# Moving four tokens in turn instead of two in the feature-major panels of a three-block transformer step

## The edit

The 67 F panels get a constant of their own for the number of token groups read in turn: 4, where the number was 2. The moved tokens come as 0, 64, 128, 192, 1, 65, ...; the bank is written contiguously as before and holds groups of four; VectorE's evictions of these banks read every fourth word in four runs of 64. The three helpers (`by_halves`, `two_halves`, `row_halves`) serve the F panels alone. The other panels keep their pairs.

```diff
+TURNS = 4
...
         def by_halves(ap):
 
-            return ap.rearrange("p a (h b) -> p a h b", h=2)
+            return ap.rearrange("p a (h b) -> p a h b", h=TURNS)
 
         def two_halves(b):
 
-            return bank[b][:, :].rearrange("p (a b h) -> p a h b", a=2, h=2)
+            return bank[b][:, :].rearrange("p (a b h) -> p a h b", a=2, h=TURNS)
 
         def row_halves(k):
 
-            return ROWS[k].rearrange("p (a h b) -> p a h b", a=1, h=2).to_broadcast([P, 2, 2, P])
+            return ROWS[k].rearrange("p (a h b) -> p a h b", a=1, h=TURNS).to_broadcast([P, 2, TURNS, T // TURNS])
...
                         for m, (x, w) in enumerate(((xh, 0), (xl, 0), (xh, 1))):
-                            mm = pe.matmul(bank[b][:, c * 256:c * 256 + 256].rearrange("p (b h) -> p b h", h=2), wv[w][:, k, c * P:(c + 1) * P],
-                                           x[:, k, :].rearrange("p (h b) -> p b h", h=2),
+                            mm = pe.matmul(bank[b][:, c * 256:c * 256 + 256].rearrange("p (b h) -> p b h", h=TURNS), wv[w][:, k, c * P:(c + 1) * P],
+                                           x[:, k, :].rearrange("p (h b) -> p b h", h=TURNS),
```

## The computation

```python
def conv_glu_ffn(h, w_up, conv_w, conv_b, w_down):
    u = h @ w_up
    u = lax.conv_general_dilated(u, conv_w[:, None, :], ...) + conv_b
    gate, up = jnp.split(u, 2, axis=-1)
    return (jax.nn.silu(gate) * up) @ w_down
...
h = h + mixer_ab(hn, ...)
h = h + conv_glu_ffn(rmsnorm(h, ffn_norm[i]), ffn_up[i], ...)
gate = jax.nn.sigmoid(rmsnorm(h, ple_norm[i]) @ ple_gate[i])
```

## Where the time went without the edit

| | |
|---|---|
| median of three runs | 949.35 us (947.13 to 950.6) |
| span of the profiled execution | 946.5 us |
| its mean granted TensorE clock | 0.997 of full speed |
| TensorE matmul busy | 930.6 us (98%) |
| TensorE weight load busy | 858.0 us (91%) |
| VectorE busy | 670.5 us (71%) |
| ScalarE busy | 574.0 us (61%) |
| DMA, mean over the span | 183 GB/s |

### Profiler output for the unedited kernel

The page is one execution under the profiler, slowest core; times in us unless marked ns, Lnnn a source line. Parts: engine busy times, 40 slices in busy tenths (PEclk is TensorE's granted clock), DMA queues, the critical chain, the costliest instruction groups (busy, mean ns, idle before and its releaser), DMA issues.

```text
span 946.5 us, 15442 instructions
## 1 busy us (share of the span) xinstructions
PE 930.6 (98%) x6186; PEld 858.0 (91%) x6186; DVE 670.5 (71%) x950; ACT 574.0 (61%) x807; POOL 141.6 (15%) x129
## 2 busy tenths in 40 slices
PE   8999999999999999999999999999999999999997
PEld 8988889999988888788999998888988999988886
DVE  5796578898964677787798986457664576874654
ACT  6957757666644676785766665357564566454443
POOL 5202203333320000000134341001000000000010
PEclk9999999999999999999999999999999999999999
DMA  9654267776576555336776755556645554555551
GB/s 297 224 181 146 75 179 191 192 207 184 212 248 242 181 185 178 134 96 172 205 204 184 206 194 203 197 178 218 223 134 179 178 178 134 179 196 204 200 176 48
DMA packets 159511, 173.66 MB, mean 183 GB/s; under 512 B 4110, under 2 KB 120320, under 8 KB 159440
## 3 DMA queue, kind: packets, MB, share of 16 engines
q1 hardware_dynamic: 157104, 167.00, 55.7%
q0 software_dynamic: 2160, 5.41, 1.7%
q10 hardware_dynamic: 176, 0.27, 0.1%
HBM read 171.59 MB, written 1.07 MB: 182 GB/s over the span
## 4 chain that ended last, share of the span: by engine, by line
PE 84%; DVE 6%; ACT 5%; issue 3%; DMA 1%; POOL 1%; POOLq 0%; ACTq 0%; DVEq 0%
PE bank L936 30%; PE bank L911 29%; PE bank L969 16%; ACT w_hi L1284 2%; DVE w_lo L1627 2%; PE bank L957 2%; PE bank L999 1%; PE bank L1073 1%; DMA w_raw<-in_ab_w_in 1%; PE bank L1019 1%; DVE x_lo L1641 1%; ACT le L1402 1%; ACT L1402 0%; PE bank L1119 0%; DVE small L1945 0%
## 5 line engine op out<-in xcount | busy, mean ns | idle before, releaser
L1627 DVE TENSOR_TENSOR w_lo<-w_raw,w_hi 128x2048 fp32r<-128x2048 f32 x154 | 351.9, 2289 | 174.8 <-ACT w_hi L1284 174.5
L1284 ACT ACTIVATE w_hi<-w_raw 128x2048 fp32r<-128x2048 f32 x155 | 296.8, 1919 | 214.2 <-PE bank L936 91.8
L936 PE MATMUL bank<-x_hi,w_hi 128*128 128x256 f32 x720 | 200.2, 278 | 0.4 <-DVE w_lo L1633 0.2
L936 PE MATMUL bank<-x_lo,w_hi 128*128 128x256 f32 x720 | 198.0, 275 | 0.0
L936 PE MATMUL bank<-x_hi,w_lo 128*128 128x256 f32 x720 | 198.0, 275 | 0.0
L936 PEld LDWEIGHTS bank<-x_hi,w_hi 128*128 128x128 f32 x720 | 138.2, 192 | 1.9 <-DVE w_lo L1633 0.7
L936 PEld LDWEIGHTS bank<-x_lo,w_hi 128*128 128x128 f32 x720 | 138.2, 192 | 0.1
L936 PEld LDWEIGHTS bank<-x_hi,w_lo 128*128 128x128 f32 x720 | 138.2, 192 | 0.0
L911 PE MATMUL bank<-w_hi,x_hi 128*128 128x512 f32 x352 | 136.8, 389 | 1.4 <-DVE kaT L1790 1.0
L911 PE MATMUL bank<-w_lo,x_hi 128*128 128x512 f32 x352 | 134.0, 381 | 0.0
L911 PE MATMUL bank<-w_hi,x_lo 128*128 128x512 f32 x352 | 133.9, 380 | 0.0
(11 more groups left out here) (355 smaller groups left out, 1454.3 us busy)
## 6 DMA issues: line engine op xcount, KB each, us to landing
w_raw<-in_ffn_up SPq DMA_DIRECT2D x88, 512.0 KB, 5.1
w_raw<-in_w_in SPq DMA_DIRECT2D x35, 1024.0 KB, 5.2
w_raw<-in_ffn_down SPq DMA_DIRECT2D x22, 1024.0 KB, 4.9
w_raw<-in_ab_w_in SPq DMA_DIRECT2D x13, 1024.0 KB, 5.8
w_raw<-in_ple_gate SPq DMA_DIRECT2D x8, 1024.0 KB, 5.0
w_raw<-in_c_w_in SPq DMA_DIRECT2D x6, 1024.0 KB, 5.1
w_raw<-in_ab_w_out SPq DMA_DIRECT2D x4, 1024.0 KB, 5.1
w_raw<-in_w_mem_kv SPq DMA_DIRECT2D x4, 1024.0 KB, 5.5
```

The source lines that it names most:

```text
L936: mm = pe.matmul(bank[b][:, c * 256:c * 256 + 256].rearrange("p (b h) -> p b h", h=2), wv[w][:, k, c * P:(c + 1) * P], x[:, k, :].rearrang ...
L1284: act.activation(w_hi(n), raw[n % RAW][:, :], ACT.Copy).then_inc(*mark("weights_hi", ("hi", n)))
L1627: dve.tensor_tensor(w_lo(n), raw[n % RAW][:, :], plain(w_hi(n)), ALU.subtract).then_inc(*mark("weights_lo", ("lo", n)))
```

## Expected

TensorE was taken as the bound; no effect (0 us) was likeliest, gains of 6 or 16 us likelier than a 16 us loss, weighed as 1.4 us below before: 948 us, range 935 to 957.

## Timing with the edit

Change in run time: +9.2%.

The kernel after takes 1035.36 us (median of four runs, 1034.38 to 1036.19), against 949.66 for the kernel before in the same comparison: ratio 1.0918, 95% interval 1.0902 to 1.0934. It is slower by 86 us. The profiled execution has a span of 1032.6 us, at a mean granted TensorE clock of 0.998.

The account below looks back on a forecast made before the run.

Parts of the forecast that it names:

- TensorE is the bound in these panels: In the 67 panels, matmuls were said to follow each other every 111 to 112 ns without idle time.
- VectorE's evictions, with room to grow by over half, would not matter: Up stages: evictions take 692 ns; VectorE waits 0.57 us ahead of each of 42, so growth would go unnoticed by TensorE.
- About 5 ns of each matmul are not columns: 256-column matmuls in the 67 panels: 111 to 112 ns against 106.7 for columns, seemingly a cost per instruction.
- gain of 6 or 16 us: Over 3216 matmuls: 16 us if all 5 ns were reading, 6 us if falling to the wider matmuls' 3 ns.
- 3 ns at 512 columns: The 512-column matmuls, which keep pairs, were put at 216.5 ns against 213.3 for their columns.
- the order of the moved tokens should leave the pace alone: Matmuls of the 67 panels: if nothing of the 5 ns depends on the read pattern, 0 us.
- The strongest way to a slower kernel: Four places read in turn disturb the moved stream: 5 ns more per matmul, 16 us, 965 us; slower had 0.22.

## Review

### Why the prediction was wrong

The main cause: a 256-column matmul that reads its moved words from four places in turn starts every 140.0 ns, one that reads from two places every 111.7 ns, and TensorE, busy for 98% of the span before, had next to no idle time to take that up in any of the 3216 of them. 28.3 ns times 3216 is 91 us, and the busy time of these matmuls grew by 90.3 us (365.4 to 455.7). TensorE's idle time gave back 2.3 us (span less busy time: 15.9 us before, 13.6 after) and a group of 512-column matmuls 1.7 us (311.8 to 310.1). The span grew by 86.1 us, the launch from 949.66 to 1035.36 us.

- *TensorE is the bound in these panels.* Right. The loss went through to the end nearly in full, while VectorE and ScalarE did the same work (672.0 and 573.5 us busy, 670.5 and 574.0 before) and waited longer for it.
- *VectorE's evictions, with room to grow by over half, would not matter.* They did not: they take 692 ns with runs of 128 and with runs of 64, so the room was not put to the test. With the matmuls alone reading by fours, and the evictions as before, the kernel took 1036.2 us, as slow as the whole change.
- *About 5 ns of each matmul are not columns, and look like a cost per instruction.* Not shown. No read order tried was faster than 111.7 ns, not even one that reads each of 64 words four times, so there was no gain of 6 or 16 us to be had from any of them. But the same working gave 3 ns at 512 columns, where a fixed cost per instruction would be 5 again. Also, the 216.5 ns of those matmuls does not come out of the starts it was read from, 0.86 us for four or 215 ns; a piece of the chain before, 276 of them in 59.77 us, gives 216.6.
- *So the order of the moved tokens should leave the pace alone.* This is the step that failed. The rows before showed one read order, pairs, running near its columns, and I took that for a matmul that does not depend on its read order. It showed only that this order is fast enough. Kernels that gave each up panel a read order of its own measured, for a matmul, 114 ns for words in order, 112 for pairs (two places in turn), 135 to 140 for fours (four places) at most distances, 221 for eights and 229 for every second word: the reads can set the pace, and pairs are the fastest order that was tried.
- *The strongest way to a slower kernel was four places disturbing the moved stream.* As it was put, without a reason why, the mechanism was right; the size was not. I priced it at 5 ns a matmul, "as much again as it now has over its columns", a number that no row tied to reading; it measured 28.3 ns. That put 965 us where 1035 came, and the upper bound of 957 below both. With no row on more than two places, the range on the slow side had no ground to be so narrow.

What was told apart, over all 67 panels: with pairs 64 words apart the kernel took 948.25 us, with fours 128 apart 1037.06 us. So, at these distances, it is the four places, not the 64 words between them. That is no general rule: fours 16, 66, 68 and 128 apart took 137 to 140 ns and 4 apart 135, but 65 apart they took 119, about a quarter of the price, and every second word, read from one place, took 229. The granted clock is no rival (0.997 of full speed before, 0.998 after), nor are the weight loads: the weights are the same in every order, and one load takes 192 ns before and 190 to 191 after (medians). Against a disturbance by other engines speaks that neighbouring panels of one run differ by their order alone: in each of four neighbouring pairs of panels, the one that read pairs 64 words apart took 5.36 us and the next one, with fours 64 apart, 6.73; such a disturbance was not tried by itself.

What stays open is how the price arises, and so which orders are slow. That a group of adjacent words is kept for a few reads, and that odd and even words can be read side by side, were each contradicted: runs of four words from four places took 137 ns, runs of two 225, every third word 229. None of these is needed for the verdict.

The Trainium skill, "SBUF — State Buffer", section "Door 1: The DMA port swizzle", says in a note that SBUF has lines of 16 bytes, that at least two consecutive hits on a line are needed for full speed, and that fp32 may be strided by up to four for free. The runs here agree only that the read order matters. Pairs 128 words apart, which by that figure change line at every word, are as fast as anything tried, at 111.7 ns, and every second word, which hits each line twice in a row, takes 229; the measurement decides, and for the moved fp32r operand of these matmuls the rule does not hold as stated.

### What to carry to other kernels

A matmul that runs near its columns tells that its present read order is fast enough, not that other orders are; give a change of the moved access pattern a wide range on the slow side. Where a kernel has many like panels, one run that gives each panel its own pattern measures eleven of them at once, as here, and two whole runs (two places at the new distance, and four places at the old one) tell which of the two properties of a change costs. For VectorE's evictions every second and every fourth word of the bank cost the same here, 692 ns, but the read that makes such a bank must be paid by TensorE.

### Unexpected of the hardware

- A step of two words in the moved fp32r operand doubled the time of a 256-column matmul: 229 ns against 114 in order; steps of three and four cost the same (229, 233).
- Two adjacent words at a time made things worse, not better: pairs 112 to 170 ns, fours 140 to 225. Runs of four words from four places are back at 137.
- Swapping words inside a group (0,2,1,3) costs what in order costs, 114 ns, and 0,4,1,5 what pairs cost, 111.7.
- One word more of distance took most of the price away: four places 64 apart 140 ns, 65 apart 119, 66 apart 139. With eight places it did not: 32 and 33 apart both 221.
- VectorE read PSUM at every fourth word as fast as at every second, 692 ns for 128x512.
